# The context's new keys by token, taken from the key tiles by two transposes instead of from a product

## What was changed

The product by token for the context computes only its values: 256 columns instead of 512. The context's keys by token are instead obtained by transposing `kT[:, g, 0:128]` for the two key heads into one bank (`krows`), after the latent values and before the first q head. ScalarE copies the values to `kvc[:, 256:512]` where it copied all 512 columns, and copies `krows` to `kvc[:, 0:256]` after the two latent value tiles. The stores to HBM stay where they are and wait for both copies. The order of products has one entry more in each layer, so later products take other banks of the rotation.

```diff
-        o += [(l, "k", 0), (l, "k", 1), (l, "kvc", 0), (l, "vl", 0), (l, "vl", 1)]
+        o += [(l, "k", 0), (l, "k", 1), (l, "vc", 0), (l, "vl", 0), (l, "vl", 1), (l, "krows", 0)]
...
-                bank = g_take((l, "kvc", 0))
+                bank = g_take((l, "vc", 0))
                 for k in range(KT):
                     if l:
                         h_ready(k)
-                    mm = pe.matmul(bank[:, :], hT[:, k, 0:P], slot_kn(s)[:, k, :], start=(k == 0), stop=(k == KT - 1))
+                    mm = pe.matmul(bank[:, 0:256], hT[:, k, 0:P], slot_kn(s)[:, k, 256:512],
+                                   start=(k == 0), stop=(k == KT - 1))
                 mm.then_inc(S("gemm_done"), 1)
                 for t in range(2):
...
                                        slot_kn(s)[:, k, 256:512], start=(k == 0), stop=(k == KT - 1))
                     mm.then_inc(S("gemm_done"), 1)
+                bank = g_take((l, "krows", 0))
+                for g in range(KVH):
+                    g_read(pe, (l, "k", g))
+                    mm = pe.transpose(bank[:, g * P:(g + 1) * P], kT[:, g, 0:CTX], ident)
+                mm.then_inc(S("gemm_done"), 1)
...
-                copy_out((l, "kvc", 0), kvc[:, :], 512)
+                copy_out((l, "vc", 0), kvc[:, 256:512], 256)
                 for t in range(2):
                     copy_out((l, "vl", t), vl[:, t, :], 256)
+                copy_out((l, "krows", 0), kvc[:, 0:256], 256)
                 for h in range(HEADS):
                     high_part(h + AHEAD)
                     copy_out((l, "q", h), qT[:, h, :], T)
                     if h == 0:
-                        g_read(ac, (l, "kvc", 0))
+                        g_read(ac, (l, "vc", 0))
+                        g_read(ac, (l, "krows", 0))
```

## What the kernel has to compute

```python
h = _rmsnorm(x, lp['norm1']) * (1 + sc1) + sh1
q, k, v, xr, gr, ga, gb = jnp.split(h @ lp['w_in'], IN_SPLITS, axis=-1)
...
k = k.reshape(B, S, N_KV_HEADS, HEAD_DIM)      # 2 heads x 128
v = v.reshape(B, S, N_KV_HEADS, HEAD_DIM)
...
# context stream, layer by layer
xp, k_l, v_l, h_l = _layer(xp, mod_ctx, lp, router_w, router_b, None, None, h0_ctx)
ks.append(k_l)
vs.append(v_l)
...
new_cache_k = jnp.stack(ks, axis=1)            # (1, 2, 128, 2, 128)
new_cache_v = jnp.stack(vs, axis=1)
```

## Where the time went without the edit

| | |
|---|---|
| median of 3 runs | 1491.88 us |
| lowest to highest | 1490.12 to 1491.93 us |
| span of the profiled execution | 1491.3 us |
| PE (TensorE matmul) busy | 1446.5 us, 97% of the span |
| DVE (VectorE) busy | 1149.7 us, 77% |
| ACT (ScalarE) busy | 867.9 us, 58% |
| POOL (GpSimd) busy | 217.4 us, 15% |
| chain of work that ended last | PE 75%, DVE 11%, ACT 4%, issue 4%, DMA 3% |
| HBM traffic | 249 GB/s over the span |

### Its profile

One profiled execution on the slowest core, in us unless ns is written; L12 is line 12 of the kernel. 1 busy time (PEld: TensorE's weight loads), 2 busy tenths in 40 slices (PEclk: granted clock), 3 DMA queues, 4 the chain that ended last, 5 costly groups with the idle time before them and its releaser, 6 DMA issues.

```text
span 1491.3 us, 20053 instructions
## 1 busy us (share of the span) xinstructions
PE 1446.5 (97%) x7649; PEld 1223.2 (82%) x7649; DVE 1149.7 (77%) x1752; ACT 867.9 (58%) x1114; POOL 217.4 (15%) x252
## 2 busy tenths in 40 slices
PE   5999999999998999999999999999999899999996
PEld 3599999889977888888868998988998688888885
DVE  4447669996657999999864675889764799999986
ACT  1333567861226877777752355788222587777774
POOL 0100034400211110000140002342012111000002
PEclk9899999999999999999999999999999999999999
DMA  9466533216558999999864565123431999999983
GB/s 343 145 224 220 175 119 120 70 61 230 220 219 309 383 405 409 408 408 409 301 217 166 184 223 173 66 77 110 170 114 73 348 368 411 411 407 409 406 336 129
DMA packets 132422, 372.00 MB, mean 249 GB/s; under 512 B 9184, under 2 KB 12640, under 8 KB 132320
## 3 DMA queue, kind: packets, MB, share of 16 engines
q1 hardware_dynamic: 113728, 326.57, 58.1%
q0 software_dynamic: 10144, 24.13, 4.5%
q10 hardware_dynamic: 8448, 19.94, 3.4%
HBM read 350.66 MB, written 19.94 MB: 249 GB/s over the span
## 4 chain that ended last, share of the span: by engine, by line
PE 75%; DVE 11%; ACT 4%; issue 4%; DMA 3%; POOL 1%; SPq 0%; POOLq 0%; DVEq 0%; ACTq 0%
PE bank L597 29%; PE bank L948 20%; PE bank L954 10%; PE bank L609 3%; DVE ring_r L1652 2%; PE bank L586 2%; DMA ring<-in_w_ada 2%; PE bank L920 2%; PE bank L632 1%; DMA expert_rows<-gb 1%; PE bank L714 1%; PE bank L709 1%; DMA tmp<-expert_rows,posu 1%; PE bank L991 1%; PE bank L1056 1%
## 5 line engine op out<-in xcount | busy, mean ns | idle before, releaser
L2034 DVE TENSOR_TENSOR spot_low<-spot,piece_high 128x2048 fp32r<-128x2048 f32 x192 | 433.7, 2287 | 33.1 <-ACT piece_high L1370 32.1
L1370 ACT ACTIVATE piece_high<-spot 128x2048 fp32r<-128x2048 f32 x192 | 366.6, 1917 | 45.0 <-PE bank L954 42.8
L948 PE MATMUL bank<-piece_high,ga_r 128*128 128x512 f32 x768 | 308.7, 402 | 2.9 <-DVE spot_low L2034 1.6
L948 PE MATMUL bank<-spot_low,ga_r 128*128 128x512 f32 x768 | 301.7, 393 | 0.0
L954 PE MATMUL bank<-piece_high,ga_r 128*128 128x512 f32 x768 | 211.0, 396 | 3.7 <-DVE ga_r L2040 3.7
L597 PE MATMUL bank<-parts_r,gb_r 128*128 128x384 f32 x704 | 213.4, 340 | 0.0
L597 PE MATMUL bank<-parts_r,ga_r 128*128 128x384 f32 x768 | 202.7, 345 | 0.0
L954 PEld LDWEIGHTS bank<-piece_high,ga_r 128*128 128x128 f32 x768 | 144.0, 188 | 39.2 <-DVE ga_r L2040 5.0
L948 PEld LDWEIGHTS bank<-piece_high,ga_r 128*128 128x128 f32 x768 | 144.3, 188 | 36.2 <-DVE spot_low L2034 2.6
L948 PEld LDWEIGHTS bank<-spot_low,ga_r 128*128 128x128 f32 x768 | 144.6, 188 | 30.6
L597 PEld LDWEIGHTS bank<-parts_r,ga_r 128*128 128x128 f32 x768 | 138.2, 188 | 5.9 <-issue 5.0
(11 more groups left out here) (365 smaller groups left out, 2491.1 us busy)
## 6 DMA issues: line engine op xcount, KB each, us to landing
spot<-in_w_gate_up SPq DMA_DIRECT2D x128, 1024.0 KB, 8.0
spot<-in_w_down SPq DMA_DIRECT2D x64, 1024.0 KB, 8.2
ring<-in_w_ada SPq DMA_DIRECT2D x24, 2048.0 KB, 8.0
ring<-in_w_in SPq DMA_DIRECT2D x22, 2048.0 KB, 8.1
expert_rows<-gb ACTq DMA_DIRECT2D x28, 512.0 KB, 6.9
ring<-in_w_attn_proj SPq DMA_DIRECT2D x4, 2048.0 KB, 8.0
ring<-in_w_rnn_proj SPq DMA_DIRECT2D x4, 2048.0 KB, 12.9
ring<-in_w_out SPq DMA_DIRECT2D x4, 2048.0 KB, 8.9
```

The costliest lines, as they stand in the source:

```text
L948: pe.matmul(out[n], high[:, 2 * q + k, :], w[:, k, n * 512:(n + 1) * 512], start=(q == 0 and k == 0 and i == 0), stop=False)
L1370: ac.activation(highs[p % HIGHS], spots[u], ACT.Copy).then_inc(S("piece_high"), 1)
L2034: ve.tensor_tensor(spots_low[u], spots[u], highs[p % HIGHS].bitcast(F32), ALU.subtract)\
```

## Measured

Faster: a run takes 0.58% less time than it did.

| | before | changed |
|---|---|---|
| median, first comparison (8 executions each) | 1491.54 us | 1481.46 us |
| lowest to highest | 1489.64 to 1495.76 us | 1479.23 to 1488.24 us |
| profiled execution's span | 1491.3 us | 1480.0 us |
| PE busy | 1446.5 us | 1434.6 us |
| DVE / ACT busy | 1149.7 / 867.9 us | 1149.1 / 867.6 us |

The two medians differ by 10.1 us. The estimate of the ratio that comes with an interval is not the plain ratio of the medians, and it is the smaller gain: 0.9942, with a 95% interval of 0.9928 to 0.9956, which is 8.6 us (6.6 to 10.7). Timed again in a second comparison, the same changed kernel took 1483.45 us against 1490.73 us: 7.3 us by the medians, and a ratio of 0.9957 (0.9942 to 0.9972), 6.4 us. Two slow executions, one of 2556.23 us of the kernel before and one of 2070.21 us of the kernel before with scratch work, are left out of all figures.

The account below looks back on a forecast made before the run. TensorE was taken as the limit at both layers' starts: 3.41 us saved less 0.45 us of transposes, net 2.96 us a layer, 5.9 us in all, gives 1486.0 us. With a little held back: 1486.2 us, range 1484.3 to 1488.8 us.

Parts of the forecast that it names:

- the term of the product: Combined product at both layers' starts: halving its width takes 3.41 us out of each layer's TensorE chain.
- weight loading: Narrowed product on TensorE: loads would not hold it up, since latent steps already run at half the pitch with them.
- nothing close behind takes it back: Behind the narrowed product: no work on GpSimd, VectorE or ScalarE, nor the bank rotation, should cancel the 2.96 us a layer.
- The context's input: Second layer: GpSimd finishes it at 781.5 us, before the narrower product's last step would start near 782.9 us.
- the split weights from VectorE: Second layer: low parts of the first two q weights end at 787.1 us; q could start near 790.7 us.
- the extra ScalarE copy of 0.38 us: Added copy, like one of the latent values; it delays the third q head's weights, which are needed two products later.
- The extra entry in the rotation of banks: Order of products in each layer: only one entry more, at the same distance, so no time lost.
- the transposes: Two added on TensorE in each layer: at most 0.45 us, from four of the same shape taking 0.9 us.
- the base of the sum: Time of the kernel before, 1491.9 us, from which the saving of 5.9 us was taken to give 1486.0 us.
- held back for later stages: Recurrent stage, where the chain goes through VectorE: a little subtracted for new engine phases, 1486.0 us becoming 1486.2 us.

## Looking back

### Why the prediction was wrong

The prediction was 1486.2 us, within 1484.3 to 1488.8 us. The first comparison gave 1481.46 us, outside it on the fast side; the direction was right. Timed again, the changed kernel took 1483.45 us, still below the range, by 0.85 us.

**The main cause of the gain.** TensorE is the limit where each layer starts, and it has less to stream there. The product by token took 6.87 us at 512 columns a step and 3.45 us at 256, in each of the two layers, and nothing else changed place on the chain but 0.22 us of transposes. 2 x (3.42 - 0.22) = 6.4 us, and in each of three pairs of traces of the two kernels (as they are, traced again, and both with scratch work in TensorE's waits at the start) the lead grew by 3.1 to 3.2 us in each changed stage. In the second pair, whose starts agree to 0.04 us, the whole spans differ by 6.6 us. At equal mean clock the medians differ by 6.9 and 7.0 us. With the narrower product alone, the keys by token left out and nothing transposed, the kernel took 1483.09 us against 1490.54 us.

**Right: the term of the product.** It was expected at 3.41 us a layer and came to 3.42 us. It was sized from the product beside it, whose steps have the target width, which also answered whether weight loading would hold the narrower steps up.

**Right: nothing close behind takes it back.** The context's input, which GpSimd finishes in the second layer, the split weights from VectorE and the extra ScalarE copy of 0.38 us all stayed off the chain. After the first layer's start the lead of the changed kernel over the one before, in their first two traces, stayed between 7.7 and 8.0 us for 590 us, through stages in which the chain goes over VectorE and ScalarE. The extra entry in the rotation of banks brought no new wait.

**Mis-sized: the transposes.** Two of them were put at 0.45 us a layer, called the most that they could take, from four of the same shape that were busy for 0.9 us. They took 0.22 us. The group of four was busy in two pairs, each with the latency of its last instruction; such busy time is a bound and not the step of the chain. That is 0.46 us over both layers. The Trainium skill, in "TensorE: Matmul & The Clock Gate", section "Part 4: PE-mode transpose", gives about 275 ns for a 128x128 bf16 transpose in the context of one kernel and says that the latency of the access to SBUF dominates it. The duration here, of float32 transposes, agrees (272 ns). The two together moved the chain on by 0.22 us, less than one of them lasts, so most of the duration overlaps with what follows.

**The step that failed: the base of the sum.** The prediction took its saving of 5.9 us off one figure for the kernel before, the 1491.9 us of three executions, and added no term for how executions differ; its range only covered small effects behind the change. But up to the first changed instruction the traces of the two kernels already differed by 4.6 us, in code that is the same: with TensorE's clock low in two stretches (30 to 40 and 44 to 51 us) the first key products took 13.55 us, with it low only from 31 to 34 us they took 10.56 us. The changed kernel alone shows both: traced again, it had the low clock from 29 to 40 and from 43 to 50 us, and 13.27 us of key products. In the first comparison six of its eight executions had a mean granted clock of 0.996 or 0.997; when it was timed again, none of ten had, and the gain fell from 8.6 to 6.4 us (from 10.1 to 7.3 us by the medians). The kernel before has executions at a high mean clock as well, 10 of 49, and they are 3.6 us shorter. So the 2.2 us between the two measurements go most likely with the clock, and with the luck of which executions were timed, and not with the change; the intervals of the two ratios overlap, so the timings alone don't prove them different. For the 1483.45 us of the second comparison, with no high clock in it, the account is another: the kernel before took 1490.73 us there, some 1.1 us under the base of the sum, the transposes took 0.5 us less than expected, 0.2 us had been held back for later stages and were not needed, and about 1 us has no cause that the runs show.

That the start of one and the same code differs between executions is shown; what sets it in one execution is not. The Trainium skill, in "TensorE: Matmul & The Clock Gate", section "What's actually happening", says that the window of the clock's activity monitor runs freely and does not reset when a kernel starts, so that the number of slow matmuls differs from run to run. The traces here agree in so far as the same code in the same place had either pattern; whether the monitor's window is the reason, no run here tests.

Another part of the span's difference is of the same kind: the last fetch of expert rows at the end of layer one took 6.59 us in one trace of the changed kernel and 5.70 us in the other, in each case on the chain. It took 0.9 us from the lead in the first pair of traces, and the end of layer two gave 1.1 us back. With the 4.6 us of the start and the 3.2 and 3.1 us of the changed stages that makes 11.1 of the 11.2 us by which the changed kernel was ahead in that pair.

### What to carry to other kernels

When a matmul computes columns that exist already in the other orientation, and TensorE is the limit there, price both ways from rows of the same trace: here 256 float32 columns over 8 steps cost 3.42 us and two 128x128 transposes 0.22 us. Take the cost of a small instruction from how far the chain moves, not from its busy time. Give the range of a forecast at least the spread of the kernel before against itself: its executions here lay between 1485.85 and 1495.76 us. Before a difference of some microseconds between two traces is put down to a change, set equal instructions beside each other and look at how far apart they are ahead of the first changed one; a start with waits on weights can hold 4.6 us by itself.

### What the runs showed of the hardware

Filling TensorE's waits at the start with six scratch matmuls, which compute nothing of use, made the kernel before faster by 0.12%, 1.8 us (ratio 0.9988, 0.9979 to 0.9996). They fit into waits for weights and kept the granted clock at 1.00 from 28 to 36 us, where it was 0.63 without them. That is less than the 4.6 us that two starts can differ by, since a stretch of low clock from 43.4 to 46.8 us remained and the key products still took 12.25 us.

What a stretch of low clock costs depends on where it falls. In the first trace of the changed kernel the one from 30.6 to 34.0 us fell on a product behind which TensorE waited for weights anyway, and the key products took 10.56 us. With the scratch matmuls an equally long one, from 43.4 to 46.8 us, fell inside the key products, which are on the chain, and they took 12.25 us, 1.7 us more. The mean granted clock of both executions is 0.997.
